# First layer's attention: layer-input products of all tiles computed in the opening heads, and a later load of the next layer's index-query chunk

### What does this kernel compute?

```python
def hybrid_layer(h, p, ...):
    u = rms_norm(h, norm_g) @ w_in
    (a_q, a_k, a_v, a_gate, i_q, i_k, i_w, r_q, r_k, r_v, r_gate) = split_cols(u)
    ...
    attn = dsa_attention(q, q_idx, i_w, k_all, v_all, k_idx_all, pos)   # 8 heads, top-256 keys by the indexer
    ret = ...                                                            # retention, 4 heads
    mixed = jnp.concatenate([attn * jax.nn.silu(a_gate), ret * jax.nn.silu(r_gate)], axis=-1)
    h = h + mixed @ w_out
    gate = jax.nn.sigmoid(rms_norm(h, ple_norm_g) @ ple_gate)
    h = h + gate * (p @ ple_proj)        # p @ ple_proj: the "layer-input product"
    return h, k, v, k_idx, r_new
```

### What does the change do?

On cores 0 and 3, in layer 0's attention stage:

- The layer inputs of the first four tiles are loaded in the stage before, into U at 12288; the other four are loaded at the start of the attention stage, into a weight slot (that of the next layer's index-query chunk, free until that chunk is loaded). So all eight have a place of their own (`PIN_OF`). The split high and low parts have four buffers instead of one, and the product two (`PP`).
- The 16 product halves are taken out of the steps where they stood and put, in order, one ahead of the heads' first exponentials, and one into each step of tile 0 and of tile 7 that has no MT, out0 or out1 filler: 1 + 8 in tile 0's heads, 7 in tile 7's. Tiles 6 to 1 and the tail have none.
- The weight pieces are staged in three buffers instead of five (U at 12288 is in use), loaded three ahead instead of five.
- The next layer's index-query chunk (2 MB, two DMAs) is loaded after tile 5's heads (third in the order) and after all product stores have landed, not at the start of the stage.

```diff
--- before.py
+++ after.py
@@ -2587,6 +2587,9 @@
             MSS, MRS = st[:, 0:4], st[:, 4:8]
             I0 = 0
             closing = deferred and n_own > 1
+            early, READY = closing and alone, 4
+            EARLY = [U[:, 12288 + 2 * P * u:12288 + 2 * P * u + 2 * P] for u in range(READY)]
+            layer_input = lambda t: I["pT"][layer].rearrange("(k p) t -> p k t", p=P)[:, :, tokens(t)]
             nth_own = {place[t]: j for j, t in enumerate(own)}
             full = lambda i: i in nth_own
             rA, rT, _ = rings()
@@ -2634,6 +2637,9 @@
                     nc.sync.sem_clear(numbers(2))
                     if sampled:
                         sp.dma_start(ST[:], I["state_ret"][layer, 0].rearrange("h d e -> d h e")).then_inc(S("state_in"), 16)
+                    if early:
+                        for u in range(READY):
+                            sp.dma_start(EARLY[u].rearrange("p (k t) -> p k t", k=2), layer_input(ORDER[u])).then_inc(sets[2]["p_in"], 16)
                     for n in range(n_pieces):
                         load_piece(sp, n)
 
@@ -2942,10 +2948,17 @@
             PT, AT = [q.bitcast(f16) for q in Q5[0:3]], Q5[3]
             G = GT
             HR, HN, TH, PIN = Q5[4:6], Q5[6], Q5[7], Q5[8]
-            PIN16 = Q5[9].bitcast(f16).rearrange("p (x n) -> p x n", x=2)
+            PIN16 = [Q5[9].bitcast(f16).rearrange("p (x n) -> p x n", x=2)]
             marks5, prefix5 = Q5[10].bitcast(bf16), Q5[11].bitcast(f16)
-            PP = Q5[15]
-            load_piece, high, low, low_pool, split_to, n_pieces = splitter(layer, loads[4], Q5[12:15] + [U[:, 12288 + 512 * j:12800 + 512 * j] for j in range(2)], shared_from=0, every=1 if deferred else 2)
+            PP = [Q5[15]]
+            if early:
+                SPARE = [W16[:, x, SLOT_OF_SOLO[1][1]].rearrange("p k n -> p (k n)").bitcast(f32) for x in range(2)]
+                PIN_OF = EARLY + [SPARE[0][:, 2 * P * u:2 * P * u + 2 * P] for u in range(n_own - READY)]
+                PIN16 += [SPARE[1][:, 2 * P * u:2 * P * u + 2 * P].bitcast(f16).rearrange("p (x n) -> p x n", x=2) for u in range(3)]
+                PP.append(SPARE[1][:, D:2 * D])
+            else:
+                PIN_OF = [PIN] * n_own
+            load_piece, high, low, low_pool, split_to, n_pieces = splitter(layer, loads[4], Q5[12:15] + ([] if early else [U[:, 12288 + 512 * j:12800 + 512 * j] for j in range(2)]), shared_from=0, every=1 if deferred else 2)
             BB = Ring(bank[1:2], ring_sems[1:2])
             LB = Ring(bank[0:1], ring_sems[6:7])
             if deferred:
@@ -2991,10 +3004,15 @@
             NARROW = [[("pp1", 0)], [("MT", 0)], [("T0", 0), ("PIN", 0)], [("out0", 0), ("out0", 1)], [("out0", 2), ("out0", 3)],
                       [("T1", 0), ("out1", 0), ("out1", 1)], [("out1", 2), ("out1", 3)], [("NORM", 0), ("pp0", 0)]]
             behind = {"PIN": 0, "pp0": 0, "T0": 2, "T1": 2}
+            if early:
+                unshared = lambda steps: [[what for what in at if what[0] not in ("PIN", "pp0", "pp1")] for at in steps]
+                WIDE, NARROW, TAIL = unshared(WIDE), unshared(NARROW), unshared([TAIL])[0]
+                OPENING = [[], [], [("MT", 0)], []] + [[("out0", q)] for q in range(4)] + [[("out1", q)] for q in range(4)] + [[], [], [("NORM", 0)], []]
+                SHARED = [("PIN", 0), ("PIN", 1)] + [(f"pp{j}", u) for u in range(n_own) for j in range(2)]
 
             def fillers_at(i, at):
 
-                steps = WIDE[at] if len(groups(ORDER[i])) == 2 else NARROW[at]
+                steps = OPENING[at] if early and i == 1 else WIDE[at] if len(groups(ORDER[i])) == 2 else NARROW[at]
                 return [(name, i - behind.get(name, 1), q) for name, q in steps if i >= behind.get(name, 1)]
             pairs = [(g, n) for g, (i, h) in enumerate(work) for n, _ in enumerate(groups(ORDER[i]))]
             order, late, made = [], [], []
@@ -3050,8 +3068,18 @@
                 if not halved or q == 3:
                     made.append(("TAKE", name, u))
 
+            def shared_next(count):
+                for _ in range(count):
+                    if SHARED:
+                        name, u = SHARED.pop(0)
+                        if name == "pp0" and 0 < u < n_own - 1:
+                            order.append(("PIN", u + 1))
+                        filler(name, u, None)
+
             for g in range(LOGITS):
                 open_head(g)
+            if early:
+                shared_next(3)
             order.extend(late)
             late.clear()
 
@@ -3090,7 +3118,10 @@
                     if h == turns5 - 1:
                         order.append(("MIX", i))
                 if deferred:
-                    for what in fillers_at(i, len(groups(ORDER[i])) * h + n):
+                    steps = fillers_at(i, len(groups(ORDER[i])) * h + n)
+                    if early and not any((name, u) in (("MT", 0), ("out0", 0), ("out1", 0)) for name, u, _ in steps):
+                        shared_next(1)
+                    for what in steps:
                         filler(*what)
                 elif n == len(groups(ORDER[i])) - 1:
                     if i == 2 and n_own > 2:
@@ -3172,8 +3203,7 @@
                         t = ORDER[i]
                         if i:
                             sp.wait_ge(S("part_lo"), i)
-                        sp.dma_start(PIN[:, 0:2 * rows(t)].rearrange("p (k t) -> p k t", k=2),
-                                     I["pT"][layer].rearrange("(k p) t -> p k t", p=P)[:, :, tokens(t)]).then_inc(S("p_in"), 16)
+                        sp.dma_start(PIN[:, 0:2 * rows(t)].rearrange("p (k t) -> p k t", k=2), layer_input(t)).then_inc(S("p_in"), 16)
 
                     def spilled(u, name, kept, src, j):
 
@@ -3188,23 +3218,29 @@
                         sp.wait_ge(S("gp"), 2 * u + 2)
                         sp.dma_start(y_tile(t), HR[u % 2][0:rows(t)]).then_inc(y_landed(layer, u % 2)[0], 16)
 
-                    AHEAD_OF = 5
+                    AHEAD_OF = 3 if early else 5
+                    if early:
+                        sp.wait_ge(S("p_in"), 16 * READY)
+                        for u in range(READY, n_own):
+                            sp.dma_start(PIN_OF[u].rearrange("p (k t) -> p k t", k=2), layer_input(ORDER[u])).then_inc(S("p_in"), 16)
                     for i in range(min(2, n_own)):
                         hidden_in(i)
-                    layer_input_in(0)
+                    if not early:
+                        layer_input_in(0)
                     for n in range(AHEAD_OF):
                         load_piece(sp, n)
-                    if alone and deferred:
-                        load_whole(sp, 1, 1, sets[1]["w_iq"])
                     for what in order:
                         if what[0] == "W" and what[1] + AHEAD_OF < n_pieces:
                             load_piece(sp, what[1] + AHEAD_OF)
                         elif what[0] == "MIX" and what[1] + 2 < n_own:
                             tile_in(what[1] + 2)
-                        elif what[0] == "PIN" and what[1] + 1 < n_own:
+                            if early and what[1] == 2:
+                                sp.wait_ge(*y_landed(0, 1, n_own))
+                                load_whole(sp, 1, 1, sets[1]["w_iq"])
+                        elif what[0] == "PIN" and what[1] + 1 < n_own and not early:
                             layer_input_in(what[1] + 1)
                         elif what[:2] == ("TAKE", "pp1") and deferred:
-                            spilled(what[2], "pp1", p_spill, PP, 1)
+                            spilled(what[2], "pp1", p_spill, PP[what[2] % len(PP)], 1)
                         elif what[:2] == ("TAKE", "out1") and deferred:
                             spilled(what[2], "out1", h_spill, HR[what[2] % 2], 0)
                         elif what[:2] == ("TAKE", "gate1"):
@@ -3262,9 +3298,9 @@
                             x = 512 * int(name[-1])
                             act.wait_ge(b.filled, b.n + 1)
 
-                            if u:
-                                act.wait_ge(*(y_landed(0, 1, u) if deferred else (S("gp"), 2 * u)))
-                            nc.scalar.activation(PP[0:r, x:x + 512], b.ap[0:r], ACT.Copy, scale=UNIT).then_inc(b.freed, 1)
+                            if u >= len(PP):
+                                act.wait_ge(*(y_landed(0, 1, u + 1 - len(PP)) if deferred else (S("gp"), 2 * u)))
+                            nc.scalar.activation(PP[u % len(PP)][0:r, x:x + 512], b.ap[0:r], ACT.Copy, scale=UNIT).then_inc(b.freed, 1)
                         elif name in ("gate0", "gate1"):
                             half_at = 512 * int(name[-1])
                             act.wait_ge(b.filled, b.n + 1)
@@ -3284,11 +3320,11 @@
                             high(act, what[1])
                         elif what[0] == "PIN":
                             u, n = what[1], 2 * rows(ORDER[what[1]])
```

(15 more changed lines are left out.)

### Where does the old version spend its time?

The page is one execution under the profiler, slowest core; times in us unless marked ns, Lnnn a source line. Parts: engine busy times, 40 slices in busy tenths (PEclk is TensorE's granted clock), DMA queues, the critical chain, the costliest instruction groups (busy, mean ns, idle before and its releaser), DMA issues. The chain is left out here.

```text
span 997.8 us, 15917 instructions; the slowest of 8 cores (41.5 to 997.8 us)
## 1 busy us (share of the span) xinstructions
PE 898.1 (90%) x5750; PEld 504.6 (51%) x5750; DVE 665.7 (67%) x1413; ACT 487.6 (49%) x942; POOL 326.4 (33%) x495
## 2 busy tenths in 40 slices
PE   2988977999899999997899998999999998999876
PEld 1653433444455555554566665654455554444453
DVE  3766997677798787875799988762366655334521
ACT  4636874886033343323766766551344343566311
POOL 1543432632244444431512122110243322242310
PEclk9999989899999999997799999999999999999989
DMA  6423222441100000102622332221564325334000
GB/s 215 122 58 106 85 64 84 127 148 64 32 11 22 11 22 11 64 1 84 233 74 76 118 123 101 66 94 43 172 207 155 107 91 228 134 124 164 1 22 15
DMA packets 47875, 91.86 MB, mean 92 GB/s; under 512 B 8608, under 2 KB 21152, under 8 KB 45600
## 3 DMA queue, kind: packets, MB, share of 16 engines
q1 hardware_dynamic: 47216, 90.48, 27.1%
q10 hardware_dynamic: 560, 0.15, 0.1%
HBM read 74.02 MB, written 16.52 MB: 91 GB/s over the span
## 5 line engine op out<-in xcount | busy, mean ns | idle before, releaser
L438 PE MATMUL PS<-W,H 128*128 128x512 f16 (+1 forms) x2256 | 497.0, 376 | 10.9 <-DVE U L2777 3.3
L438 PEld LDWEIGHTS PS<-W,H 128*128 128x128 f16 x2256 | 219.0, 99 | 246.5 <-issue 8.6
L1275 DVE TENSOR_SCALAR_CACHE_REDUCE KIT<-SC,cand,rank 128x384 bf16<-128x384 f32 (+1 forms) x124 | 107.8, 870 | 3.1
L424 POOL TENSOR_SCALAR U<-U,cols 128x512 f32<-128x512 f32 (+1 forms) x48 | 38.7, 806 | 152.7 <-ACT W L410 151.1
L1941 PE MATMUL PS<-W,H 128*128 128x512 f16 x384 | 86.5, 379 | 1.7 <-PEq L893 1.7
L410 ACT ACTIVATE W<-U,cols 128x512 f16<-128x512 f32 (+1 forms) x104 | 70.8, 704 | 3.8 <-DMA U<-w_chunks 3.8
L3282 ACT ACTIVATE U<-PS 128x512 f16<-128x512 f32 (+3 forms) x96 | 46.3, 488 | 51.8 <-PE PS L3452 51.6
L1198 ACT ACTIVATE KIT<-SC,st 128x896 bf16<-128x896 f32 (+3 forms) x62 | 67.6, 1090 | 5.5 <-POOL st L1209 3.5
L3403 DVE SCALAR_TENSOR_TENSOR U<-PS,U 128x512 f16<-128x512 f32 (+3 forms) x96 | 52.7, 551 | 23.3 <-ACT U L3282 22.8
L426 POOL TENSOR_TENSOR W<-U,W 128x512 f16<-128x512 f32 x48 | 65.1, 1357 | 4.0
L1941 PEld LDWEIGHTS PS<-W,H 128*128 128x128 f16 x384 | 36.8, 98 | 45.2 <-issue 3.6
(11 more groups left out here) (320 smaller groups left out, 1391.0 us busy)
## 6 DMA issues: line engine op xcount, KB each, us to landing
U<-w_chunks SPq DMA_DIRECT2D x104, 256.0 KB, 3.3
W<-w_chunks SPq DMA_DIRECT2D x16, 1024.0 KB, 7.9
U<-x_prompt SPq DMA_DIRECT2D x16, 512.0 KB, 4.4
p_spill<-U SPq DMA_DIRECT2D x8, 512.0 KB, 5.1
h_spill<-U SPq DMA_DIRECT2D x8, 512.0 KB, 2.7
U<-h_spill SPq DMA_DIRECT2D x8, 512.0 KB, 4.5
KIT<-p_spill SPq DMA_DIRECT2D x8, 512.0 KB, 5.7
U<-w_kvi SPq DMA_DIRECT2D x16, 164.0 KB, 4.3
```

The costliest lines, as they stand in the source:

```text
L438: last = nc.tensor.matmul(b.ap[0:r, 0:w], H16[:, x, k, here], slot[:, y, k, 0:w], start=k == 0 and x + y == 0, stop=k == KT - 1 and x == 1)
L1275: nc.vector.tensor_scalar(MARKS[:, 0:length(t)], tile_scores(j), cand[:, j:j + 1].bitcast(f32), rank[:, j:j + 1], ALU.is_ge, ALU.add, accu ...
```

### How fast was the old version?

| | us |
|---|---|
| time before, median of 3 runs (lowest to highest) | 996.56 (993.36 to 997.16) |
| profiled execution, its time | 999.1 |
| span of core 3 (slowest) in it | 997.8 |
| span of core 0 | 990.9 |
| the next slowest, core 1 | 928.2 |

### Faster or slower?

The kernel now needs 1.4% more time.

The changed kernel took 1008.99 us (median; 1007.97 to 1011.89) against 996.58 us before: a ratio of 1.0136, with a 95% interval of 1.0106 to 1.0166. The forecast was 989.8 us. Some executions of any of these kernels show a lower clock on one half of the chip and take some per cent longer; all medians here are of the others.

What follows compares the result with a forecast made beforehand. TensorE was taken to bound the stage, VectorE close behind in wide tiles. Gains of 17 us less costs of about 5 in tile 7's heads and 5 in tile 0's gave about -7 us: 989.8 us, range 983 to 998.

Steps and rivals of the forecast that it cites:

- what the late tiles give back: Tiles 6 to 1 and the tail: halves taken out there were to save 17 us in sum.
- 9.5 us for three narrow tiles: Late narrow tiles: each loses two halves and most waits for the copies, about 3.2 us a tile, 9.5 in all.
- 4.5 for three wide ones: Late wide tiles: each loses two halves, but VectorE then ends last, so 1.5 us saved each, 4.5 in all.
- 3 for the tail: Behind the last head: one half removed with its waits, saving 3 us.
- +5 us for eight more halves: Tile 0's heads: 10.4 us of work at full clock, less 3.6 us idle filled and part returned by earlier clock.
- an earlier clock: Opening: a busier engine should see the full clock some 10 us earlier, returning part of the eight halves' cost.
- The strongest rival named, a clock that stays at 0.50: Opening: eight halves cost 19 us instead of 5, time about 1003 us; slower by over 0.5% had chance 0.10.
- Five more halves: Tile 7's heads: five halves added there were to cost about 5 us.
- The chunk's later load and the stores: Opening: later load removes traffic, product stores replace it; ScalarE waiting for stores could slow it; no size given.

### Why was the prediction wrong?

**The main cause.** The change moves 13 of 16 halves of the layer-input product (a half is six matmuls of TensorE), some 17 us of matmuls, out of the late tiles (6 to 1) and the tail (what stands behind the last head), where they cost almost nothing, into the heads of tiles 0 and 7, where they cost time. On the slowest core the stage went from 218.7 to 229.1 us: 5.7 us longer in tile 0's heads, 6.8 us in tile 7's, 2.1 us shorter in all the rest. With the 13 halves cut to a sixth in the kernel before, where they stood, that kernel took 997.97 us against 996.4 us beside it, so no less; from tile 6 to the tail TensorE was busy 10.5 us less and the stretch was 1.9 us shorter. With the new buffers and loads kept and only the halves back in their old places, the stage took 218.7 us again.

**The step that failed: what the late tiles give back.** The prediction counted 9.5 us for three narrow tiles, 4.5 for three wide ones and 3 for the tail, 17 in all. The measured return was 2.1 us. It rested on TensorE being busy 22.47 of 23 us and 25.93 of 27 us. But a busy share of 94% says only that TensorE had something to do, not that it ended last. With the halves gone it had 12.7 us less to do from tile 6 on, and its waits for VectorE and ScalarE, as the profile lists them, rose from 9.2 to 20.0 us: for the gated output at each tile's end 5.6 us instead of 0.8, for the maxima 3.9 instead of 1.0, for the exponentials 3.5 instead of 0.2. At those places heads, norm and gated output run through VectorE and ScalarE one behind the other, and the halves had been laid into just that time. In the tail it is plainest: sum of squares 1.06 us on ScalarE, root 0.33 and 0.54 us on GpSimd, normalization 0.75 us on VectorE stand behind each other, TensorE waits 3.63 us for them, and the end of the tail came 0.4 us sooner, not 3. The two halves that had stood in this wait had also kept the clock up: behind it the twelve transposes and the 96 matmuls of the last output projection took 23.8 us at a granted clock of 0.93, against 22.0 us at 1.00 before, so that the tail lost 1.7 us behind the stage, a cost that the prediction did not have. The prediction saw VectorE close behind in the wide tiles (24.40 of 27 us) and discounted for it; it gave full value to the narrow ones, where VectorE was busy only 14.26 of 23 us. Low shares on both other engines do not exclude that a chain through them ends last for a few microseconds at each tile's end.

The Trainium skill, page "Perfetto Trace Analysis", section "Identifying the Most-Contended Engine", says that TensorE's matmul busy share is not a good measure of how close a kernel is to roofline. This case adds that it is none of what removed matmuls give back either: TensorE was busy 153.63 of 163.18 us, and taking 12.7 us away gave 2.1.

**Tile 0's heads: the sum right, its parts not.** The prediction had +5 us for eight more halves: 10.4 us of matmuls, less 3.6 us of idle time filled and less some 2 us by an earlier clock. It was 5.7 us. But idle time fell only from 3.6 to 2.3 us, by 1.3, while busy time grew by 7.1 us (23.35 against 16.30) and not by 10.4: by the difference the earlier clock gave back about 3.4 us. That the sum came out is in part luck. The granted clock was 0.50 (1.2 GHz) for the first 6.4 us of the stage and 0.96 on average over the next 19.2, where before the change it had been 0.50 from 467 to 484 us. The Trainium skill, page "TensorE: Matmul & The Clock Gate", section "Part 1: The HAM clock gate", calls the throttled state the default that activity releases; the trace agrees in direction, the fuller opening having the full clock sooner. The strongest rival named, a clock that stays at 0.50, did not come about. The time that the prediction gave for it, about 1003 us, lies nearer to the measured one, but the loss has another reason.

**Tile 7's heads: the direction right, the size short.** Five more halves were to cost 5 us and cost 6.8. With only tile 0's halves moved, tile 7's heads, free of halves, took 33.1 us; with seven in them they took 42.4, so 9.3 us for seven, 1.33 each, the whole time of a half; 9.0 of the 9.3 us are TensorE's busy time. Yet less work for TensorE would have given back little of them: with the 13 moved halves cut to a sixth in the changed kernel (all of the seven among them), tile 7's heads still took 40.7 us, TensorE being busy for only 34.1 of them, and with ScalarE's copies shortened as well 40.1. There the halves waited 5.4 us, in the heads of tiles 0 and 7 together, for ScalarE to copy the half ahead out of the one PSUM bank that they share, against 1.5 us in the changed kernel, so the copies end nearly as late as the matmuls. The prediction priced matmuls alone here and has no term for this path. Two other costs show in the traces. The first half of the output projection (out0) stands one step later, so that the step between it and the second (out1) that had no filler is gone; both use that same PSUM bank, and out1's first matmuls wait 1.58 us for VectorE's addition of out0, where they had waited 0.65. In the timelines of PE, after the change:

```profile
512.22 1.47 PE L438 MATMUL PS<-W,H 128*128 128x512 f16 x6 [1.58 <-DVE U L3411]
```

and before it:

```profile
505.56 1.47 PE L438 MATMUL PS<-W,H 128*128 128x512 f16 x6 [0.65 <-DVE U L3375]
```

And the first steps of tile 7 find ScalarE with a queue: it works without a gap from 481.66 to about 491.5 us on exponentials, high parts, copies and weight splits. The Trainium skill, page "Perfetto Trace Analysis", section "Optimizing Tensor Performance", advises that independent groups of matmuls rotate through PSUM banks so that one's evacuation overlaps the next; the 1.58 us is that case. A second bank for the fillers, and out0 in its old step, were not tried; how much of tile 7's loss either would save stays open.

**The chunk's later load and the stores.** Neither matters in the stage: with all of the change but the placement (and the chunk later still) the stage was unchanged, and the profile lists no wait of ScalarE for a store in the opening. Nor did it help to move copies: eight of them on VectorE made it 1007.80 us, shortened ones 1008.62, and without the half ahead of the first exponentials tile 0's heads were 2.7 us shorter and tile 7's, with one half more, 2.3 us longer (1009.91 us).

**The sum.** Predicted: -17 + 5 + 5 = -7 us. Measured in the stage of the slowest core: -2.1 + 5.7 + 6.8 = +10.4 us. Of the 17 us between them 15 are the return that did not come. With the 1.7 us behind the stage it is 12.1 us, against 12.4 us between the medians.

### What carries over to other kernels?

Work laid into a tile's end as filler may cost nothing there, however busy the engine looks; before moving it, ask what the engine would do in its place, by following what the next instruction waits for, and not by the busy share of the stretch. The quickest test is to shorten the filler where it stands: here that showed 2 to 3 us to be had, not 14, and would have settled the change before it was made. Where the shortened filler still hands its result on, as here by a copy out of a shared PSUM bank, the test prices its matmuls and not the filler: in the opening it gave back 4.2 of 10.4 us. Idle time elsewhere is a good place only for as much as fits: eight halves in tile 0's heads cost about half of their time, and seven in tile 7's the whole of it.

### What did the runs show of the hardware?

Single waits of a few microseconds and less were followed by a lower clock. After the change the granted clock fell in the late tiles, where it had been 1.00: 0.98 on average from tile 6 to the tail. Behind a wait of 0.94 us the four transposes of one tile's end took 1.05 us, but behind one of 1.64 us those of another took 0.66 us, so the one wait alone does not tell it.

The clearest case is the tail. In the three kernels with both product halves in it, the twelve transposes took 1.47 us, and it was 22.0 us from them to the next transposes, on both cores in each of them. In the six kernels with none there TensorE waited 3.6 us, the transposes took 1.53 to 2.82 us, and it was 22.1 to 24.8 us to the next ones. So the fillers had also kept the clock up, and what their absence costs changes from one execution to the next.

The other side of it is how exactly such a stage repeats: with the halves back in their old places, with other buffers and loads, each of the three stretches was within about 0.1 us of that of the kernel before.
